# Another order of work in the router stage of a mixture-of-experts decoder layer

**Trace summary.** The page is one execution under the profiler, slowest core; times in us unless marked ns, Lnnn a source line. Parts: engine busy times, 40 slices in busy tenths (PEclk is TensorE's granted clock), DMA queues, the critical chain, the costliest instruction groups (busy, mean ns, idle before and its releaser), DMA issues.

```text
span 1182.7 us, 16371 instructions
## 1 busy us (share of the span) xinstructions
PE 1105.4 (93%) x6498; PEld 454.0 (38%) x6498; DVE 387.7 (33%) x993; ACT 142.8 (12%) x318; POOL 27.9 (2%) x63
## 2 busy tenths in 40 slices
PE   5999996899999999989898899999999898989896
PEld 4746354333333333333333333333333333333332
DVE  3627657223222222222222132222322222223154
ACT  1322213010000000000000100000000000000112
POOL 2300020000000000000000000000000000000000
PEclk9999997899999999999999999999999999999998
DMA  7833094599999999999999999999999999999941
GB/s 270 277 146 119 35 403 161 215 429 427 428 428 426 428 426 431 428 427 430 428 427 429 429 426 427 428 428 428 429 427 429 429 427 430 428 427 429 426 169 40
DMA packets 42334, 433.88 MB, mean 367 GB/s; under 512 B 6691, under 2 KB 7851, under 8 KB 17720
## 3 DMA queue, kind: packets, MB, share of 16 engines
q1 hardware_dynamic: 40224, 428.74, 86.7%
q0 software_dynamic: 1488, 4.48, 1.0%
q10 hardware_dynamic: 584, 0.14, 0.1%
HBM read 429.04 MB, written 4.30 MB: 366 GB/s over the span
## 4 chain that ended last, share of the span: by engine, by line
PE 69%; DMA 26%; DVE 3%; ACT 1%; issue 1%; DVEq 0%; SPq 0%; ACTq 0%
PE bank L921 27%; DMA ring<-in_w_up_dram 25%; PE bank L965 12%; PE bank L900 6%; PE bank L587 5%; PE bank L683 4%; PE bank L613 3%; PE bank L879 3%; PE bank L949 1%; PE bank L569 1%; PE bank L995 1%; PE bank L876 1%; PE bank L912 1%; PE bank L955 1%; PE bank L788 1%
## 5 line engine op out<-in xcount | busy, mean ns | idle before, releaser
L921 PE MATMUL bank<-ring,aT 128*64 128x512 f32 x1536 | 348.9, 600 | 27.6 <-DMA ring<-in_w_up_dram 27.3
L921 PEld LDWEIGHTS bank<-ring,aT 128*64 128x64 f32 x1536 | 107.1, 137 | 253.6 <-issue 200.5
L965 PE MATMUL bank<-ring,arena 128*64 128x512 f32 x768 | 169.6, 594 | 0.2
L1728 DVE TENSOR_TENSOR h<-h,bank 128x512 f32<-128x512 f32 (+1 forms) x96 | 65.6, 684 | 178.2 <-PE bank L900 175.9
L921 PE MATMUL bank<-arena,aT 128*64 128x512 f32 x512 | 115.8, 596 | 3.5 <-DMA arena<-in_w_up_dram 3.5
L1745 DVE TENSOR_SCALAR arena<-bank 128x256 f32<-128x256 f32 x64 | 27.2, 425 | 245.7 <-PE bank L921 244.4
L1754 DVE COPY aT<-bank 64x512 f32<-64x512 f32 x32 | 22.2, 694 | 244.9 <-PE bank L965 244.9
L1219 ACT ACTIVATE arena<-arena 128x256 f32<-128x256 f32 x64 | 26.7, 417 | 548.1 <-DVE arena L1745 548.1
L965 PEld LDWEIGHTS bank<-ring,arena 128*64 128x64 f32 x768 | 53.8, 137 | 100.9 <-issue 98.2
L900 PE MATMUL bank<-aT,arena 128*128 128x512 f32 (+1 forms) x192 | 83.5, 622 | 1.4 <-DVE aT L1754 0.9
L587 PE MATMUL bank<-ring,aT 128*128 128x512 f32 (+1 forms) x192 | 65.8, 611 | 0.0
(11 more groups left out here) (291 smaller groups left out, 741.7 us busy)
## 6 DMA issues: line engine op xcount, KB each, us to landing
ring<-in_w_up_dram SPq DMA_DIRECT2D x96, 2048.0 KB, 32.6
ring<-in_w_down_dram SPq DMA_DIRECT2D x48, 2048.0 KB, 33.3
arena<-in_w_up_dram SPq DMA_DIRECT2D x32, 2048.0 KB, 33.1
arena<-in_w_down_dram SPq DMA_DIRECT2D x16, 2048.0 KB, 33.3
ring<-in_w_in_dram SPq DMA_DIRECT2D x3, 2048.0 KB, 14.6
ring<-in_w_in_dram SPq DMA_DIRECT2D x4, 1024.0 KB, 8.8
ring<-in_w_out_dram SPq DMA_DIRECT2D x1, 4096.0 KB, 12.9
ring<-in_w_ple_gate_dram SPq DMA_DIRECT2D x2, 2048.0 KB, 13.4
```

The costliest lines, as they stand in the source:

```text
L921: mm = pe.matmul(bank[n][CAP * hf:CAP * hf + CAP, :], xT[:, odd, 2 * j + a, :], up_cols(x, j, a, hf, n), start=False, stop=(j == 3 and a = ...
L965: mm = pe.matmul(bank[4][CAP * hf:CAP * hf + CAP, :], actT[:, b, t, :], tile_of(x, UP_TILES + t)[:, 1024 * b + 512 * hf:1024 * b + 512 * h ...
L1728: tt(part, part, bank[5 + j % 2][at:at + ROWS[c], :], ALU.add).then_inc(s_free[j % 2], 1)
```

**Old kernel.**

| what | value |
|---|---|
| time, median of 3 runs | 1184.19 us (1183.71 to 1184.77) |
| the profiled execution, time | 1184.47 us |
| the profiled execution, span | 1182.7 us |
| TensorE busy | 1105.4 us (93%) |
| VectorE busy | 387.7 us (33%) |
| ScalarE busy | 142.8 us (12%) |
| GpSimd busy | 27.9 us (2%) |
| DMA moved | 433.88 MB, 367 GB/s on average |

**Task.**

```python
def decoder_layer(h, p, conv_prev, ssm_prev, prm):
    mix, new_conv, new_ssm, v_rows = token_mixers(rmsnorm(h, prm['norm_mix_g']), conv_prev, ssm_prev, prm)
    h = h + mix                                  # token_mixers ends in: concat([y, m]) @ w_out
    m = rmsnorm(h, prm['norm_moe_g'])
    h = h + moe(m.reshape(-1, D_MODEL), prm['w_router'], prm['b_router'], prm['w_up'], prm['b_up'],
                prm['w_down'], prm['b_down']).reshape(h.shape)
...
def moe(x, w_router, b_router, w_up, b_up, w_down, b_down):
    logits = x.astype(jnp.float32) @ w_router.astype(jnp.float32) + b_router.astype(jnp.float32)
    top_v, top_i = lax.top_k(logits, TOP_K)                  # top 4 of 32 experts
    gates = jax.nn.softmax(top_v, axis=-1).astype(x.dtype)
...
        h = x_pad[tok] @ w_up[e] + b_up[e]                   # up: 1024 -> 2048
...
        return (act @ w_down[e] + b_down[e]) * g[:, None]    # down: 1024 -> 1024
```

**Patch.** The output product is made in smaller pieces, and turned rows, logits and the selection come between them. The reciprocal root goes from VectorE to GpSimd. The first gather no longer takes chunk 1 from its three bf16 parts: it multiplies h of that chunk, in fp32, by a selection matrix that carries the root. The places of chunks 2 and 0 are selected ahead of chunk 1's. The first expert's bias is put ahead of the last part of the gather, and the semaphores that open the experts are raised earlier on VectorE.

```diff
             def logits(c):
-                stored(pe, ("mT", c, 0))
-                stored(pe, ("mT", c, 1))
                 o = open_bank(("lg", c))
                 for k in range(KD):
+                    if k % 4 == 0:
+                        stored(pe, ("mT", c, k // 4))
                     mm = pe.matmul(o[0:ROWS[c], 0:NE], aT[:, k, TOK[c]], wrt[:, k, :],
                                    start=(k == 0), stop=(k == KD - 1))
...
             out_product(2)
-            out_product(0)
+            out_product(0, 0)
+            turn_rows(2)
+            out_product(0, 1)
             pe.wait_ge(S["wrt_ok"], 1)
-            turn_rows(2)
             logits(2)
-            out_product(1, (0,))
+            out_product(1, 0)
             turn_rows(0)
-            out_product(1, (1,))
-            turn_rows(1)
+            out_product(1, 1, range(4, 6))
             logits(0)
-            logits(1)
+            turn_rows(1, (0,))
+            out_product(1, 1, range(6, 8))
...
+            turn_rows(1, (1,))
+            logits(1)
             o = open_bank("pos1")
...
             pe.wait_ge(S["sel_ok"], 1)
-            gather(0, 3)
+            pe.wait_ge(S["m3_ok"], 2)
+            for d in range(KD):
+                cols, out = pass_columns(d)
+                pe.matmul(out, mbs[0:96, cols], sel[0:96, 0, 2, :], start=(d == 0), stop=False)
+                for t in range(3):
+                    pe.matmul(out, mbf[:, 0, t, cols], sel[:, 0, 0, :], start=False, stop=False)
...
+            up_bias(0, 0)
+            pe.wait_ge(S["sel0_ok"], 1)
+            for d in range(KD):
+                cols, out = pass_columns(d)
+                mm = pe.matmul(out, h[:, 1, cols], sel_rs, start=False, stop=(d == KD - 1))
+            mm.then_inc(S["xt_full"], 1)
...
+            def row_rstd(n):
+                c = ORDER[n]
+                out, sums = rs_o[:, c:c + 1], ss_o[:, c:c + 1]
+                v, t = nwt[:, 0, 0:1], nwt[:, 1, 0:1]
+                pool.wait_ge(S["hss"], n + 1)
+                step(pool.tensor_scalar(v, sums, 1.0 / D, EPS, ALU.mult, ALU.add))
+                step(pool.tensor_scalar(out.bitcast(I32), v.bitcast(I32), -0.5, float(0x5f3759df), ALU.mult, ALU.add))
+                step(pool.tensor_scalar(v, v, -0.5, None, ALU.mult))
+                for k in range(3):
+                    step(pool.tensor_scalar(t, out, v, out, ALU.mult, ALU.mult))
+                    last = pool.tensor_scalar(out, t, 1.5, out, ALU.add, ALU.mult)
...
+            row_rstd(0)
+            row_rstd(1)
             pool.wait_ge(S["m3_ok"], 1)
             pool.memset(gsel, 0.0).then_inc(S["tables"], 1)
+            row_rstd(2)
...
             residual(0)
-            row_rstd(0)
+            residual(1, (0,))
+            turned_rows(2)
+            residual(1, (1,))
             rest(0, 1)
-            rest(0, 2)
-            residual(1)
-            turned_rows(2)
-            row_rstd(1)
...
             choose(0)
+            turned_rows(0)
+            residual(2, (0,))
+            rest(0, 2)
             rest(1, 1)
-            residual(2, (0,))
-            turned_rows(0)
-            rest(1, 2)
+            choose(1)
+            turned_rows(1, (0,))
             residual(2, (1,))
-            turned_rows(1)
-            row_rstd(2)
-            choose(1)
-            choose(2)
-            rest(2, 1, 0)
-            rest(2, 1, 1)
...
+            turned_rows(1, (1,))
...
-            after(places(0))
-            pick(0, 0)
-            rest(2, 2, 0)
-            rest(2, 2, 1)
+            n = places(0, two)
+            dve.wait_ge(S["oh_tab"], 3)
+            choose_bias(0, 0)
+            after(n)
+            tt(sel[:, 0, two, :], others, pos_t[:, two, 0:1].to_broadcast([P, 2, CAP]), ALU.is_equal).then_inc(S["sel_ok"], 1)
+            for sem in (S["up_free"], S["act_ready"]):
+                dve.sem_inc(sem, 1)
+            for sem in s_free:
+                dve.sem_inc(sem, S_BASE)
+            rest(1, 2)
+            choose(2)
+            o = filled(dve, "pos1")
+            stt(prk[:, 1, 0:NE], o[:, 0:NE], 1.0, mask_b[:, 1, :], ALU.add, ALU.mult).then_inc(freed("pos1"), 1)
+            dve.wait_ge(freed("pos1"), PS["pos1"][2] + 1)
+            after(places(0, slice(1, 2)))
+            ts(sel_rs, iota[:, :], pos_t[:, 1, 0:1], rs_o[:, 1:2], ALU.is_equal, ALU.mult).then_inc(S["sel0_ok"], 1)
...
+            rest(2, 1)
...
-            dve.wait_ge(S["oh_tab"], 3)
-            choose_bias(0, 0)
             dve.wait_ge(S["gm_in"], 16)
             gathered(0, 1)
+            rest(2, 2)
...
             dve.wait_ge(S["tables"], 9)
-            for sem in (S["up_free"], S["act_ready"]):
-                dve.sem_inc(sem, 1)
-            for sem in s_free:
-                dve.sem_inc(sem, S_BASE)
```

More of the change, by code:

```diff
@@ L72, in plan_psum @@
     turned = lambda c: [(("mT", c, 0), 1, more), (("mT", c, 1), 1, more)]
-    jobs += turned(2) + [(("lg", 2), 1, more)] + turned(0) + turned(1)
-    jobs += [(("lg", 0), 1, more), (("lg", 1), 1, more), ("pos", 4, more), ("pos1", 2, more), ("end_moe", 0, None)]
+    jobs += turned(2) + [(("lg", 2), 1, more)] + turned(0) + [(("lg", 0), 1, more), (("mT", 1, 0), 1, more)]
+    jobs += [("pos", 4, more), (("mT", 1, 1), 1, more), (("lg", 1), 1, more), ("pos1", 2, more), ("end_moe", 0, None)]
     jobs += [(("nT", c, hf), 1, b + hf) for c, b in ((2, 0), (0, 3), (1, 5)) for hf in range(2)]
@@ L201, in build @@
         strict_b = small[:, :, :].rearrange("p a b -> p (a b)")[:, 0:P // 2].bitcast(BF16)
+        sel_rs = strict[:, 0:CAP]
         mask_b = small[:, :, :].rearrange("p a b -> p (a b)")[:, CAP:CAP + 48].bitcast(BF16).rearrange("p (c e) -> p c e", c=NCH)
@@ L247, in build @@
             "lexp m1_ok m2_ok m3_ok m_ok mask_ok mix_done mix_ok moe_done mss ngm_ok npass_ok "
-            "ns_out pads par_in pb_in pch pg_sig pg_sum pp_free pp_full pr_in pt_free pt_full r1_ok rs_p_ok rso_ok sel_ok sig_ready sumsq tables "
+            "ns_out pads par_in pb_in pch pg_sig pg_sum pp_free pp_full pr_in pt_free pt_full r1_ok rs_p_ok rso_ok sel0_ok sel_ok sig_ready sumsq tables "
             "u_in up_free up_full v_in v_out vch vgb_in vinit vn_ok w_used wmask wo_half wo_in wrt_in wrt_ok wsp_in "
@@ L535, in _ @@
                 pool.memset(table, value).then_inc(S["tables"], 1)
+            def row_rstd(n):
[9 more added lines that the diff above has]
+                    last = pool.tensor_scalar(out, t, 1.5, out, ALU.add, ALU.mult)
+                    if k == 2:
+                        last.then_inc(S["rso_ok"], 1)
+                    else:
+                        step(last)
+            row_rstd(0)
+            row_rstd(1)
             pool.wait_ge(S["m3_ok"], 1)
             pool.memset(gsel, 0.0).then_inc(S["tables"], 1)
+            row_rstd(2)
+            pool.wait_ge(S["v_out"], 16)
+            pool.wait_ge(S["hf_out"], 16)
+            pool.wait_ge(S["ns_out"], 16)
             pool.wait_ge(S["v_out"], 16)
@@ L815, in _, with out_product, turn_rows @@
                 transposed(("cat", c, 1), us, c)
-            def out_product(c, halves=(0, 1)):
-                if halves[0] == 0:
+            def out_product(c, hf=None, ks=range(4, 8)):
+                if ks[0] == 4 and hf != 1:
                     stored(pe, ("cat", c, 1))
-                rows_product("wo", c, w_o, range(4, 8), first=False, split=True, halves=halves)
-            def turn_rows(c):
-                for hf in range(2):
+                rows_product("wo", c, w_o, ks, first=False, last=ks[-1] == 7, split=True,
+                             halves=(0, 1) if hf is None else (hf,))
+            def turn_rows(c, halves=(0, 1)):
+                for hf in halves:
                     stored(pe, ("wo", 2) if c == 2 else ("wo", c, hf))
@@ L835, in logits @@
                 close_bank(("lg", c), mm)
+            m0, m1, m2 = (mask_b[0:ROWS[c], c, :] for c in range(NCH))
             out_product(2)
-            out_product(0)
+            out_product(0, 0)
+            turn_rows(2)
+            out_product(0, 1)
             pe.wait_ge(S["wrt_ok"], 1)
-            turn_rows(2)
             logits(2)
-            out_product(1, (0,))
+            out_product(1, 0)
             turn_rows(0)
-            out_product(1, (1,))
-            turn_rows(1)
+            out_product(1, 1, range(4, 6))
             logits(0)
-            logits(1)
-            m0, m1, m2 = (mask_b[0:ROWS[c], c, :] for c in range(NCH))
+            turn_rows(1, (0,))
+            out_product(1, 1, range(6, 8))
             pe.wait_ge(S["tables"], 2)
@@ L866, in _, with gather @@
             pe.wait_ge(bank_free[2], BANK_END[1][2])
-            def gather(x, parts=None):
+            def gather(x):
                 for d in range(KD):
-                    if parts and d % 4 == 0:
-                        pe.wait_ge(S["m3_ok"], parts + d // 4)
                     cols = slice(2 * P * (d // 2) + d % 2, 2 * P * (d // 2 + 1), 2)
```

(76 more changed lines are left out.)

**Forecast.** Once the experts run, the weight stream was taken to bound the kernel. The terms 4.9 + 3.3 + 5.0 - 1.5 = 11.7 us off gave a forecast of 1172.5 us, range 1168.5 to 1177.0.

**Effect.** The kernel now needs 0.72% less time.

The changed kernel took 1177.93 us (median of 20 runs, 1173.53 to 1191.45), the kernel before 1185.05 us in the same 20 rounds (1182.40 to 1198.93). The ratio is 0.9928, 95% interval 0.9898 to 0.9957: faster by 0.7%, about 8.5 us, with 5 to 12 us inside the interval. All ratios here are formed from the runs in the faster of two states of the chip and not from the two medians, whose quotient is 0.9940 here. Applied to the 1184.19 us of the kernel before, the ratio gives 1175.7 us.

What follows compares the result with a forecast made beforehand.

Steps and rivals of the forecast that it cites:

- The weight stream bounds the experts, and it starts when the first tile has been used.: Experts: weight stream at 429 GB/s, busy share 1.01, sets the time; its steady part starts after the first tile, at 219.98 us.
- 4.9 us from raising the first expert's semaphores early.: TensorE ahead of the first bias: with the release moved and the bias ahead of the rows, 4.9 us go.
- 3.3 us from the first gather without the last chunk's parts.: First gather: its 3.25 us wait for the last chunk's third part goes by taking the chunk in fp32 from h.
- Gather, bias and fp32 matmuls in line: TensorE ahead of the experts' product: gather, bias and eight fp32 matmuls in line cost some 1.5 us more.
- About 5 us from an earlier last mask.: Selection in the new order: last mask about 5 us earlier, though TensorE's filled wait for turned rows was 5.13 us.
- The reciprocal root on GpSimd: Root of nine dependent steps moved to GpSimd: about 3 us against 1.9 us, already held in the mask's 5 us.
- The danger that the prediction named: GpSimd root: at 2 us per dependent step the last root takes 18 us, time 1187.5 us; chance of slower 0.04.
- Every microsecond by which the first expert starts earlier comes off the end.: First expert's start to kernel end: an earlier start should shorten the whole time by the same amount.

**Why the prediction came out high on the gain.**

The prediction was a fall of 11.7 us to 1172.5 us, in a range of 1168.5 to 1177.0. The direction was right. The ratio gives 1175.7 us, within the range; the median of 1177.93 us lies 0.9 above it, in runs where the kernel before took 1185.05. The 7.1 us that the traces show at the start of the weight stream would take the 1184.19 us of the kernel before to 1177.1, just outside. So the forecast owes its place in the range to the range's width, and not to every step: two steps failed.

**The main cause of the gain is one step: VectorE raises the first expert's semaphores before its gate tables, not after.** With this alone moved in the kernel before, the time fell by a ratio of 0.9915 (0.9867 to 0.9963), as much as with the whole change (0.9928, 0.9898 to 0.9957). With everything changed but this and the place of the first bias, which was put behind the gather again, the ratio was 1.0006 (0.9960 to 1.0052). By the traces the earlier semaphores alone brought the first refetch of a weight tile (the DMA issued when the first expert has used its first tile, which starts the steady weight stream) 5.7 us forward, the rest of the change alone 2.8 us, and both together 7.1 us.

Point by point:

- *The weight stream bounds the experts, and it starts when the first tile has been used.* Right. In the changed kernel and in five variants of the two kernels, the last wait for weights near the end moved by as much as the first refetch, within 0.2 us.
- *4.9 us from raising the first expert's semaphores early.* Right: the first expert's product started 4.7 us earlier with it alone, and the refetch another 1.0 us, since the first tile then ran at a clock that rose sooner.
- *3.3 us from the first gather without the last chunk's parts.* This step failed. The wait went, but the fp32 matmuls that replaced it took 3.68 us in line at half clock. Gather, bias and fp32 matmuls in line were put at 1.5 us more than before; they took 6.49 us (201.78 to 208.27), against 3.15 for the gather before (206.19 to 209.34), so 3.3 more. With the bf16 parts put back in the changed kernel, a wait of 2.0 us returned and the product still started 0.1 us earlier, the first refetch 1.3 us earlier.
- *About 5 us from an earlier last mask.* Right in kind, mis-sized: it came 30.26 - 26.31 = 3.95 us earlier, counted from VectorE's first residual addition. The reciprocal root on GpSimd was put at 3 us. Two of the three took 3.2 us (179.20 to 182.42, 184.76 to 187.95), but the last, on the path, took 4.4 (195.59 to 200.01): one of its steps took 1.29 us, where the other two took 0.24 and 0.21, and it lasted as long as VectorE's subtraction beside it (196.28, 1.23 us). With the roots on VectorE again the last mask came 0.5 us earlier. The danger that the prediction named, 2 us for each dependent GpSimd step, didn't come: in the first two roots a step began 0.27 to 0.45 us behind the one before.
- *Every microsecond by which the first expert starts earlier comes off the end.* This step failed. The product started 42.89 - 34.10 = 8.8 us earlier, the first tile took 6.65 us instead of 4.93, and 7.1 us were left. Against the kernel before with only the semaphores raised early it is plainer: the rest of the change starts the product 4.1 us earlier and the refetch only 1.4 us earlier, as the first tile takes 3.90 us in that kernel.

What took that back is TensorE's clock, which the prediction's sum left out. In the changed kernel TensorE stood idle for 4.3 us ahead of the last mask. Its clock fell in that wait, stood at 0.50 (1.2 GHz) through gather, bias and fp32 matmuls, and rose only 6 us into the product; in the kernel before it was at 0.50 there too, but rose 2.6 us into the product. With that wait filled by matmuls whose result is not used, the clock was full from the gather on, the first tile took 3.70 us and the first refetch came 4.6 us earlier. So at least 4.6 us of the changed stage are the clock's price, shown by that run's trace, in which the added matmuls also held up the last mask's matmul by 1.0 us; the times (ratio to before 0.9854, 0.9776 to 0.9931) agree, but their interval overlaps that of the changed kernel.

Of the order alone, without the early semaphores, the fp32 chunk and the GpSimd roots, no kernel was run, nor of the first bias's place alone; what they bring by themselves stays open.

**What to carry to other kernels.**

Look first for a semaphore that an engine raises at the end of a queue of work that its waiter doesn't need: moving it alone brought 5.7 us in the traces here, against 7.1 for the whole change, and by the times as much as the whole change. Where a stage ends in a stream, measure to the point that starts the stream (here the first tile's reuse), not to the first instruction of the next stage, and price the instructions between them at the clock that the rows show. An idle wait on TensorE cost twice here: the wait, and the slow instructions behind it. In the kernel before, eight matmul records behind a wait of 5.1 us took 5.95 us at a clock of mostly 0.50; with the wait filled by other work, eight of the same shape took 3.70 at 1.00.

**What the runs showed of the hardware.**

TensorE was busy without a break from 201.8 to 208.3 us in the changed kernel, with bf16 gather, bias and narrow fp32 matmuls, and the clock still stood at 0.50; in the kernel before with only the first expert's semaphores raised early, where bf16 gather, bias and the product follow each other from 206.20 us, it was at 0.83 over 210 to 212 us and full behind that. What in that work held the clock down isn't settled. With chunk 1 of the gather taken in bf16 in place of fp32, the clock rose 37.6 us from VectorE's first residual addition, against 40.1 us; but with fp32 and the reciprocal roots on VectorE it rose at 38.9 us, so kernels with the same fp32 matmuls differ by half as much. The Trainium skill, "TensorE: Matmul & The Clock Gate", section "What's actually happening", says that a gate passes half or all of the clock depending on how busy TensorE has been; the trace agrees on the two levels, while the busy share of these rows alone does not tell when the clock rises.

In the changed kernel a GpSimd instruction on 128x1 elements took 1.29 us instead of 0.21 to 0.24 when VectorE's subtraction of two tensors began 0.01 us ahead of it. The same instruction took 1.28 us beside a subtraction of 1.23 with chunk 1 of the gather taken from its bf16 parts, and 1.29 beside 1.23 with TensorE's wait filled by unused matmuls. With the first expert's semaphores behind the gate tables again, the subtraction (1.22 us) began 0.21 us ahead of it, and it took 1.07. In all four traces it ended 0.06 to 0.07 us behind the subtraction. The Trainium skill, "SBUF — State Buffer", section "SBUF: two separate sides", says that a VectorE operation with two inputs in SBUF holds the shared port pair for its whole length and a GpSimd operation that reads SBUF waits until it is through. These rows agree.
